# Pairwise terms of a gated recurrence on VectorE: a predicated copy replaced by multiply and add, and two half-width subtractions by one full-width subtraction and a negated absolute value

## What was changed

`gather` forms the product of the PSUM bank and the mask in the buffer `part[m]` and adds it to `AT`, in two instructions for each h, each of them waited for; it was one predicated copy for each h, with one wait for both. `distance` subtracts the reference from `b` over the whole width and then takes the smaller of the difference and its negative, each instruction waited for; it was two subtractions over half the elements each, in opposite order, with one wait for both.

```diff
                 def gather(m, v, banks):
                     for h in range(2):
-                        step(dve.copy_predicated(AT[m][h], mask(f"level{v}").bitcast(I32), blocks(bank(m, banks + h))), wait=(h == 1))
+                        step(dve.tensor_tensor(blocks(part[m]), blocks(bank(m, banks + h)), mask(f"level{v}"), ALU.mult))
+                        step(dve.tensor_tensor(AT[m][h], AT[m][h], blocks(part[m]), ALU.add))
 
                 def distance(m, v):
 
                     size = 2 ** (v + 1)
                     wide = lambda ap: ap.rearrange("p (a b) -> p a b", b=size)
-                    first, later = slice(0, size // 2), slice(size // 2, size)
-                    ref = wide(b[:, m, :])[:, :, size // 2 - 1:size // 2].to_broadcast([P, T // size, size // 2])
-                    step(dve.tensor_tensor(wide(E[m])[:, :, first], ref, wide(b[:, m, :])[:, :, first], ALU.subtract), wait=False)
-                    step(dve.tensor_tensor(wide(E[m])[:, :, later], wide(b[:, m, :])[:, :, later], ref, ALU.subtract))
+                    ref = wide(b[:, m, :])[:, :, size // 2 - 1:size // 2].to_broadcast([P, T // size, size])
+                    step(dve.tensor_tensor(wide(E[m]), wide(b[:, m, :]), ref, ALU.subtract))
+                    step(dve.scalar_tensor_tensor(E[m], E[m], -1.0, E[m], ALU.mult, ALU.min))
                     VP.done(dve, f"d{v}_{m}")
```

## The computation

```python
def gated_recurrence_chunked(q, k, v, logf):
    ...
    def step(state, inp):
        qc, kc, vc, lc = inp
        b = jnp.cumsum(lc, axis=2)
        o_inter = jnp.einsum('bhtd,bhdv->bhtv', qc * jnp.exp(b), state)
        diff = b[:, :, :, None, :] - b[:, :, None, :, :]
        decay = jnp.exp(jnp.where(causal[:, :, None], diff, -jnp.inf))
        a = jnp.einsum('bhtd,bhtsd,bhsd->bhts', qc, decay, kc)
        o_intra = jnp.einsum('bhts,bhsv->bhtv', a, vc)
        b_last = b[:, :, -1:, :]
        new_state = jnp.exp(b_last[:, :, 0, :])[..., None] * state + \
            jnp.einsum('bhsd,bhsv->bhdv', kc * jnp.exp(b_last - b), vc)
        return new_state, o_inter + o_intra
```

## The kernel as it stood

| what | value |
|---|---|
| median of 3 runs (lowest, highest) | 4217.17 us (4213.9, 4219.87) |
| profiled execution: its own time, its span in the trace | 4217.17 us, 4215.3 us |
| TensorE busy | 3564.6 us, 85% |
| VectorE (DVE) busy | 1311.6 us, 31%, 2236 instructions |
| ScalarE (ACT) busy | 725.9 us, 17% |
| mean granted TensorE clock | 0.908 |
| DMA | 696.67 MB, mean 165 GB/s |

### One profiled run, no edit

One profiled execution on the slowest core, in us unless ns is written; L12 is line 12 of the kernel. 1 busy time (PEld: TensorE's weight loads), 2 busy tenths in 40 slices (PEclk: granted clock), 3 DMA queues, 4 the chain that ended last, 5 costly groups with the idle time before them and its releaser, 6 DMA issues. The chain is left out here.

```text
span 4215.3 us, 49433 instructions
## 1 busy us (share of the span) xinstructions
PE 3564.6 (85%) x20384; PEld 1885.7 (45%) x20384; DVE 1311.6 (31%) x2236; ACT 725.9 (17%) x1285; POOL 82.4 (2%) x68
## 2 busy tenths in 40 slices
PE   8998659979968889999877787999977778699996
PEld 3433344434447754344333435545432344455453
DVE  1102650131046631764244822101013383311011
ACT  0002331010134320100141211111104221211110
POOL 0000000000011200000000000000000000000000
PEclk9999879989989989999979787999987878799998
DMA  4221103122031021674202114999972110399996
GB/s 156 80 95 48 41 2 110 65 75 77 38 130 48 33 82 64 232 266 175 70 2 80 40 40 167 429 429 429 429 320 100 61 60 20 136 417 429 428 430 277
DMA packets 130035, 696.67 MB, mean 165 GB/s; under 512 B 13072, under 2 KB 18704, under 8 KB 99664
## 3 DMA queue, kind: packets, MB, share of 16 engines
q1 hardware_dynamic: 110176, 650.13, 38.3%
q10 hardware_dynamic: 17392, 35.85, 2.2%
q0 software_dynamic: 2304, 8.39, 0.6%
HBM read 652.91 MB, written 41.42 MB: 165 GB/s over the span
## 5 line engine op out<-in xcount | busy, mean ns | idle before, releaser
L190 PE MATMUL banks<-work_a,weight_ring 128*128 128x512 f32 x1280 | 566.3, 604 | 60.4 <-PEq L140 36.6
L190 PE MATMUL banks<-residual,weight_ring 128*128 128x512 f32 x1280 | 561.9, 601 | 44.1 <-PEq L140 44.1
L2603 PE MATMUL banks<-weight_ring,work_c 128*64 128x512 f32 x2240 | 493.5, 593 | 25.6 <-DMA weight_ring<-in_w 23.9
L190 PEld LDWEIGHTS banks<-work_a,weight_ring 128*128 128x128 f32 x1280 | 247.5, 194 | 378.8 <-issue 355.1
L190 PEld LDWEIGHTS banks<-residual,weight_ring 128*128 128x128 f32 x1280 | 245.6, 193 | 355.6 <-issue 355.6
L190 PE MATMUL banks<-work_b,weight_ring 128*128 128x512 f32 x768 | 334.3, 592 | 4.9 <-DVE work_b L412 2.9
L2603 PEld LDWEIGHTS banks<-weight_ring,work_c 128*64 128x64 f32 x2240 | 176.7, 137 | 334.5 <-issue 287.0
L2592 PE MATMUL banks<-tmp,work_b 128*128 128x128 f32 x2368 | 279.0, 279 | 34.8 <-DVEq L2685 34.8
L2592 PEld LDWEIGHTS banks<-tmp,work_b 128*128 128x128 f32 x2368 | 271.9, 195 | 63.5 <-DVEq L2685 35.1
L2618 PE MATMUL banks<-weight_ring,tmp 128*64 128x512 f32 x1120 | 248.0, 594 | 29.0 <-ACT tmp L2650 29.0
L2693 DVE TENSOR_TENSOR tmp<-tmp,banks 128x512 f32<-128x512 f32 x35 | 37.9, 1082 | 725.5 <-PE banks L2603 725.5
(11 more groups left out here) (536 smaller groups left out, 3642.3 us busy)
## 6 DMA issues: line engine op xcount, KB each, us to landing
weight_ring<-in_w SPq DMA_DIRECT2D x210, 2048.0 KB, 17.6
weight_ring<-in_conv_w_in SPq DMA_DIRECT2D x16, 2048.0 KB, 12.8
work_b<-in_w_ada_chunks SPq DMA_DIRECT2D x12, 2048.0 KB, 7.5
work_c<-in_w_ada_chunks SPq DMA_DIRECT2D x12, 2048.0 KB, 7.4
expert_rows<-work_c ACTq DMA_DIRECT2D x35, 512.0 KB, 10.3
weight_ring<-in_ple_gate SPq DMA_DIRECT2D x8, 2048.0 KB, 10.0
weight_ring<-in_rwkv_w_rkvz SPq DMA_DIRECT2D x8, 2048.0 KB, 8.6
rwkv_scratch<-tmp ACTq DMA_DIRECT2D x48, 256.0 KB, 2.0
```

What stands on the lines that cost most here:

```text
L190: last = pe.matmul(bank, w[:, c, m:m + size], src[:, c, :], start=(c == 0), stop=(c == kc - 1))
L2603: ins = pe.matmul(k.ps[side[h], 2 + j, :], xb[:, c, side[h]], slots[j][h][:, c, :], start=(c == 0), stop=(c == DC - 1))
```

## Forecast, written ahead of the run

The prediction took VectorE to bound the recurrence levels: gather +43, distance +18 and vanished waits -1 sum to 60 us, from 4217 to 4277 us, with a range of 4262 to 4291 and a 0.96 chance of slower.

## Measured

The kernel now needs 1.7% more time.

The median went from 4215.53 us (the three runs above and one more, 4207.53 to 4219.87) to 4284.38 us (4 runs, 4282.95 to 4286.96). The ratio is 1.0166, with a 95% interval of 1.0148 to 1.0184: slower by 1.7%, or 68.9 us by the medians (62 to 78 us by the interval). The profiled execution after took 4278.93 us, its span is 4277.1 us, 61.8 us longer than the span before.

The account below looks back on a forecast made before the run.

Parts of the forecast that it names:

- VectorE bounds the levels: In the recurrence's seven levels, run once per layer: VectorE, busy 53.9 us of 60, hardly waits, so its added time lengthens the kernel.
- The new gather: In the recurrence levels: four waited-for VectorE instructions take about 2.9 us instead of 1.36, 28 times, +43 us.
- The new distance: In the recurrence levels: full-width subtraction and negated absolute value take 1.56 us instead of 0.91, 28 times, +18 us.
- Nothing else moves: Nothing else leaves VectorE, TensorE's products stay, its clock is already at 0.50; VectorE's few tenths of waiting vanish, -1 us.
- The sum of 60 us to 4277 us: Whole kernel: 43 + 18 - 1 = 60 us, from 4217 to 4277 us, 1.4% slower.
- The way out: In long matmul stages: TensorE's mean clock rises after lighter load, returning 60 us, about 4215 us; chances 0.02 same, 0.02 faster.

## Afterwards

### Why the prediction was right

The main cause is VectorE's own instruction time, with the waits between its instructions, in the seven levels of the recurrence: seven levels a layer, two layers, and 4.39 us more in each level (7.42 to 11.81 us), 61 us in all. The span in the trace grew by 61.8 us, the median of the timed executions by 68.9 us.

- **VectorE bounds the levels, so that its time is the kernel's time.** Right. Before the change VectorE waited 0.5 us for TensorE in the 55 us of one layer's levels, after it not at all. With the whole change but the absolute value moved to ScalarE, which idled there, the levels became 10.1 us shorter a layer, all of VectorE's time that was taken away, and the kernel took 4261.21 us in place of 4284.38.
- **The new gather: 1.36 to 2.9 us, 28 times, +43 us.** Right. A predicated copy (716 ns) did in one pass of 512 elements what now takes two passes of 691 ns each, and a gather went to 2.91 us. With the new gather alone the kernel took 4257.09 us against 4218.99 before, +38 us; the 95% interval of the ratio, 1.0062 to 1.0099, is +26 to +42 us, so the timing alone would put the term slightly lower than forecast. Its trace has 1.51 us more a gather in the levels, or 42 us in 28.
- **The new distance: 0.91 to 1.56 us, 28 times, +18 us.** Right. Two passes over half the elements (425 and 418 ns, the second starting 0.34 us after the first) became two over all of them (692 ns each). With the new distance alone the kernel took 4236.33 us, +17 us, and its trace has 0.66 us more a distance, or 18 us in 28. In the levels of one layer the two parts add up to the whole, 18.1 + 9.2 = 27.3 us; by the medians they sum to 55 us, and the whole change had 69 (or 65 against the later runs of the kernel before), a gap that no trace settles.
- **Nothing else moves.** Nearly. The forecast said that TensorE's clock had nothing to lose in this stage, as its granted value was 0.50 (1.2 GHz) in the levels, and it lost nothing there (0.50 and 0.52 in the two layers after). But behind the levels, in the state update of the second layer, the kernel before got the upper level and the changed one did not at the same place. State update and normalisation took 2.2 us more in both layers together. That this comes of the change is not shown: with the new distance alone the same part was 5.0 us shorter than before, with the new gather alone 2.7 us longer, and in the twelve layers of the six traces it took 19.5 to 24.4 us.
- **The sum of 60 us to 4277 us, against a measured 4284.38.** The levels and last gathers give 60.8 us in the trace, the state update 2.2 us, all else -1.2 us. The profiled execution took 4278.93 us and the other four 4282.95 to 4286.96, so the forecast is 7 us under the median. As a growth, 60 us were forecast and 68.9 us measured by the medians, with an interval of 62 to 78 us: the forecast lies just below it. The levels were forecast to 1 us; the 7 us beyond the spans' 61.8 lie in executions without a trace, and their place stays open. Times go along with the mean clock of the execution: the profiled one had 0.903, the others 0.900 to 0.903, the slowest of them 0.900. The kernel before does the same without any change: ten executions lie between 4208.24 us at 0.912 and 4224.61 us at 0.907. Luck has a part in how close the spans come: what lies ahead of the first recurrence stage, the same code in all six traced kernels, took 2368.7 to 2378.7 us, and in the two traces compared it happened to differ by 1.8 us.
- **The way out, that TensorE's clock rises elsewhere and gives the 60 us back.** It did not happen. Outside the recurrence stages the two traces differ by 1.2 us. The mean clock fell from 0.908 to 0.903, and that is arithmetic: 4215.3 us at 0.908 and 61.8 more at 0.50 give 0.902. In the traced pair the lower mean is an effect of the longer stage and not its cause.

Were the waits to blame rather than the instructions? The change adds 112 waits, in which VectorE waits for its own last instruction. With the same four instructions a gather but two waits in place of four, a gather took 2.65 us in place of 2.91, so a wait costs 0.13 us by the gathers and about 0.115 us by the starts of neighbours (0.725 against 0.61 us). At that price 112 waits are an estimated 13 to 15 us of the 61; the rest is the time of the instructions themselves. Only half of the gather's waits were removed; the wait between a distance's two instructions could not go, as the second reads what the first writes.

The duration of such a pass can be foreseen from its size. The Trainium skill, page "VectorE: DVE Perf Modes", section "The TRN2 errata — SBUF-src ops pay a fixed extra latency per instruction", gives (N+151)/0.96 ns for a float32 tensor_tensor add, measured there as 691 ns at 512 elements; an estimate by that formula for 256 elements is 424 ns. This case's traces have 691 and 425 ns, the 691 also with one operand in PSUM. The Trainium skill, same page, section "The DRAIN you can't avoid", measured for eight tensor_copy instructions that a semaphore after each costs nothing extra; for the float32 tensor_tensor of 128x512 here the measurement differs, 0.61 us to the next start without a wait and 0.725 with one, and it decides. The Trainium skill, page "Vector Engine (DVE) Microarchitecture Reference", section 5.2, states 1.0417 ns per column plus about 75 ns per instruction after overlap, measured on streams of 32-bit integers, from which an estimate for 512 columns is 0.608 us; the trace agrees, with 0.61 us from start to start without a wait.

### What to carry to other kernels

First find the engine that never waits in the stretch that changes; there, count its instructions times (duration + wait), read both from neighbours in the timeline, and the sum is close to the change of the kernel's time: here 60 us forecast, 60.8 us in the part that changed, and 68.9 us by the medians, of which some 7 us stay unexplained. A masked copy that becomes multiply and add doubles VectorE's passes over the data (1.36 to 2.91 us a gather), and splitting a range in halves with opposite signs is cheaper than a full pass plus an absolute value, even though both have two instructions (0.91 against 1.56 us). If such a pass has to exist, an engine that idles in the same stretch can take it for nothing: ScalarE took 28 of them, and the levels of both layers together were 20.2 us shorter than with the whole change. And compare the stage that was changed, not only the kernel's time: code that nobody touched differed by up to 10 us between the traces here.

### What the runs showed of the hardware that was not expected

The rise of TensorE's granted clock can fall in the middle of a chain of small products, and its place decides microseconds. Windows of the kernel before, in the state update of the second layer, with the clock behind the busy times:

```profile
3505.00:3515.00 10.00, 9.67 (x45) 6.64 (x43) 3.37 (x10) 1.20 (x2) 0.00 (x0) 0.50 0.01 2
3515.00:3525.50 10.50, 5.92 (x33) 3.17 (x30) 5.44 (x12) 4.50 (x8) 0.00 (x0) 0.99 0.00 0
```

and its timeline on either side of 3515 us, with VectorE's wait for TensorE in brackets:

```profile
3512.42 0.35 DVE L2317 SCALAR_TENSOR_TENSOR hgrn_state<-hgrn_state,hgrn_last,banks 128x128 f32<-128x128 f32 x1 [1.11 <-PE banks L2236]
...
3514.20 0.35 DVE L2317 SCALAR_TENSOR_TENSOR hgrn_state<-hgrn_state,hgrn_last,banks 128x128 f32<-128x128 f32 x1 [1.11 <-PE banks L2236]
...
3517.82 0.35 DVE L2317 SCALAR_TENSOR_TENSOR hgrn_state<-hgrn_state,hgrn_last,banks 128x128 f32<-128x128 f32 x1 [0.41 <-PE banks L2236]
...
3518.83 0.35 DVE L2317 SCALAR_TENSOR_TENSOR hgrn_state<-hgrn_state,hgrn_last,banks 128x128 f32<-128x128 f32 x1 [0.34 <-PE banks L2236]
```

With the clock at 0.50 a step of the chain takes 1.78 us (a wait of 1.11 us), at 0.99 it takes 1.01 to 1.09 us (waits of 0.34 and 0.41 us). TensorE had been busy for 9.67 of the 10 us before the rise. In the kernel after it was busy for all 10 us at the same place of the second layer's update, without a rise, and the update stays at the lower level to its last step:

```profile
3565.00:3575.00 10.00, 10.00 (x47) 6.90 (x46) 3.19 (x10) 0.05 (x1) 0.00 (x0) 0.50 0.01 2
...
3578.69 0.35 DVE L2317 SCALAR_TENSOR_TENSOR hgrn_state<-hgrn_state,hgrn_last,banks 128x128 f32<-128x128 f32 x1 [1.11 <-PE banks L2236]
```

The same code, state update and normalisation, thus took 21.7 us in one layer of the kernel before and 24.2 us in the other, and in the kernel with the new distance alone, where the waits of the chain fall to 0.34 us in both layers, 21.4 and 19.5 us. What sets the place of the rise is not settled here, nor why the mean clock of whole executions of one kernel differs (0.907 to 0.912 in ten of the kernel before, whose times span 16 us).
